# VectorE's program written out for both layers instead of looped over

### Which function is being tuned?

```python
for l in range(DEPTH):                      # DEPTH = 2
    x = x + 0.5 * swiglu(x, g_ffn1[l], w1_gate[l], w1_up[l], w1_down[l])
    y, states = token_mixer(x, ...)         # four head groups, see below
    x = x + y
    x = x + 0.5 * swiglu(x, g_ffn2[l], w2_gate[l], w2_up[l], w2_down[l])

def swiglu(x, g, w_gate, w_up, w_down):
    h = rmsnorm(x, g)                       # g: the norm weights of this layer
    return (silu(h @ w_gate) * (h @ w_up)) @ w_down
# in the mixer: mLSTM gates get the biases c_bi[l], c_bf[l];
# HGRN2 forget gates get a lower bound lb[l], a cumulative softmax over layers
```

### What was edited?

VectorE's loop over layers becomes a Python loop, so that its instructions exist once for each layer, with `l` a constant. The three tiles that held one layer's weights, bounds and biases are gone, and the instructions read the two-layer tiles at a constant place. The loops of VectorE inside each feed-forward part stay, and so do the layer loops of the four other engines.

```diff
-        gcol = sb("gcol", [P, 3 * KC])
-        lb = sb("lb", [P, 2 * H])
-        cb = sb("cb", [H, 2])
...
             def norm(l, k):
                 dve.wait_ge(sem("rstd_ready"), l * 3 + (k + 1))
                 for c in range(KC):
-                    dve.scalar_tensor_tensor(h_T[:, c, :], x_T[:, c, :], gcol[:, k * KC + c:k * KC + c + 1], rstd[:, :],
+                    dve.scalar_tensor_tensor(h_T[:, c, :], x_T[:, c, :], gcols[:, l, k * KC + c:k * KC + c + 1], rstd[:, :],
                                              MUL, MUL).then_inc(sem("h_ready"), 1)
...
-                dve.tensor_scalar(CG(0), sg[0:H, 0, :], cb[:, 0:1], None, ADD)
+                dve.tensor_scalar(CG(0), sg[0:H, 0, :], cbias[:, l, 0:1], None, ADD)
...
-                    dve.tensor_scalar(FD[:, h, :], E1[:, h, :], lb[:, h:h + 1], 1.0, MUL, ADD)
+                    dve.tensor_scalar(FD[:, h, :], E1[:, h, :], lbs[:, l, h:h + 1], 1.0, MUL, ADD)
...
-            with dve.Fori(0, DEPTH) as l:
-                dve.tensor_copy(gcol[:, :], gcols[:, bass.ds(l, 1), :].rearrange("p a n -> p (a n)"))
-                dve.tensor_copy(lb[:, :], lbs[:, bass.ds(l, 1), :].rearrange("p a n -> p (a n)"))
-                dve.tensor_copy(cb[:, :], cbias[:, bass.ds(l, 1), :].rearrange("p a n -> p (a n)"))
-                dve.drain()
+            dve.drain()
+            for l in range(DEPTH):
                 norm(l, 0)
                 ffn(l, 0)
                 stream(l, 0, 0.5)
```

More of the change, by code:

```diff
@@ L1268, in memory_inputs @@
                 dve.wait_ge(sem("w_in_copied"), l * NTK + tk(S_MV, 4))
-                dve.tensor_scalar(CG(0), sg[0:H, 0, :], cb[:, 0:1], None, ADD)
-                dve.tensor_scalar(CG(3), sg[0:H, 1, :], cb[:, 1:2], None, ADD)
+                dve.tensor_scalar(CG(0), sg[0:H, 0, :], cbias[:, l, 0:1], None, ADD)
+                dve.tensor_scalar(CG(3), sg[0:H, 1, :], cbias[:, l, 1:2], None, ADD)
                 dve.drain()
@@ L1368, in forget @@
                 for h in range(H):
-                    dve.tensor_scalar(KD[:, h, :], KD[:, h, :], lb[:, H + h:H + h + 1], None, MUL)
+                    dve.tensor_scalar(KD[:, h, :], KD[:, h, :], lbs[:, l, H + h:H + h + 1], None, MUL)
             def forget_sum(l):
@@ L1407, in hgrn @@
                 level_mask(l, len(LEVELS) - 1)
-                dve.tensor_copy(lbt[:, 0, :], lb[:, 0:H]).then_inc(sem("levels_done"), 1)
+                dve.tensor_copy(lbt[:, 0, :], lbs[:, l, 0:H]).then_inc(sem("levels_done"), 1)
             def end_product(l):
```

### Where does the old version spend its time?

One profiled execution on the slowest core, in us unless ns is written; L12 is line 12 of the kernel. 1 busy time (PEld: TensorE's weight loads), 2 busy tenths in 40 slices (PEclk: granted clock), 3 DMA queues, 4 the chain that ended last, 5 costly groups with the idle time before them and its releaser, 6 DMA issues.

```text
span 1728.3 us, 26008 instructions
## 1 busy us (share of the span) xinstructions
PE 1636.9 (95%) x9152; PEld 1334.2 (77%) x9152; DVE 761.3 (44%) x1444; ACT 331.1 (19%) x896; POOL 211.2 (12%) x265
## 2 busy tenths in 40 slices
PE   6999999999898999999979999999998889999998
PEld 4888885767777778888858888766687777788887
DVE  4444212757568644442134441137465685344411
ACT  1000001433565200000000000014246551000000
POOL 2000000232435000000000000002324440000000
PEclk9999999999899999999989999999998999999999
DMA  8877452311455368784468765432116453687652
GB/s 286 293 239 246 132 176 99 121 56 56 140 138 168 92 195 291 250 275 132 129 202 285 243 213 149 140 121 99 57 56 206 119 143 117 214 272 243 214 160 65
DMA packets 234796, 295.19 MB, mean 171 GB/s; under 512 B 10216, under 2 KB 215320, under 8 KB 230968
## 3 DMA queue, kind: packets, MB, share of 16 engines
q1 hardware_dynamic: 224480, 196.32, 37.8%
q0 software_dynamic: 8608, 95.79, 16.0%
q10 hardware_dynamic: 1592, 1.61, 0.3%
HBM read 287.43 MB, written 73.33 MB: 209 GB/s over the span
## 4 chain that ended last, share of the span: by engine, by line
PE 87%; DVE 4%; ACT 3%; issue 3%; DVEq 2%; DMA 1%; ACTq 1%
PE bank L1807 37%; PE bank L1824 18%; PE bank L1847 7%; PE bank L2203 6%; PE bank L2261 3%; PE bank L1777 3%; PE bank L1853 2%; PE bank L2001 2%; PE bank L1843 1%; PE bank L2063 1%; ACT TM L1013 1%; DMA cst<-in_constants 1%; DVEq L1661 1%; PE bank L2081 0%; PE bank L1951 0%
## 5 line engine op out<-in xcount | busy, mean ns | idle before, releaser
L1807 PE MATMUL bank<-h_T,ring 128*128 128x264 f32 x2816 | 637.7, 390 | 19.0 <-DVE h_T L1115 19.0
L1807 PEld LDWEIGHTS bank<-h_T,ring 128*128 128x128 f32 x2816 | 541.7, 193 | 115.4 <-DVE h_T L1115 21.0
L1824 PE MATMUL bank<-act_T,ring 128*128 128x264 f32 x1408 | 313.9, 386 | 0.0
L1824 PEld LDWEIGHTS bank<-act_T,ring 128*128 128x128 f32 x1408 | 267.5, 190 | 45.8
L1122 DVE TENSOR_SCALAR sg<-sg 128x264 f32<-128x264 f32 x88 | 26.2, 298 | 351.7 <-ACT sg L713 351.7
L1124 DVE RECIPROCAL sg<-sg 128x264 f32<-128x264 f32 x88 | 158.7, 1803 | 6.4
L1847 PE MATMUL bank<-ring,h_T 128*128 128x256 f32 (+2 forms) x512 | 155.4, 459 | 3.2 <-DVE h_T L1115 3.2
L713 ACT ACTIVATE sg<-bank 128x264 f32<-128x264 f32 x88 | 34.4, 391 | 618.8 <-PE bank L1807 618.8
L2203 PE MATMUL bank<-wuk,TM 128*128 128x260 f32 x512 | 137.4, 415 | 0.0
L1847 PEld LDWEIGHTS bank<-ring,h_T 128*128 128x128 f32 x512 | 97.5, 194 | 51.4 <-issue 38.4
L1135 DVE SCALAR_TENSOR_TENSOR x_T<-bank,x_T 128x264 f32<-128x264 f32 x32 | 13.8, 432 | 258.6 <-PE bank L1824 258.6
(11 more groups left out here) (430 smaller groups left out, 1501.7 us busy)
## 6 DMA issues: line engine op xcount, KB each, us to landing
ring<-in_w_gate SPq DMA_DIRECT2D x44, 1024.0 KB, 7.7
ring<-in_w_up SPq DMA_DIRECT2D x44, 1024.0 KB, 10.0
ring<-in_w_down SPq DMA_DIRECT2D x64, 704.0 KB, 6.5
out_s_swa_k<-in_cache_swa_k POOLq DMA_DIRECT2D x16, 2047.0 KB, 10.0
out_s_swa_v<-in_cache_swa_v POOLq DMA_DIRECT2D x16, 2047.0 KB, 15.0
ring<-in_w_in SPq DMA_DIRECT2D x16, 1024.0 KB, 6.5
ring<-in_w_in SPq DMA_DIRECT2D x16, 512.0 KB, 4.7
ring<-in_w_out SPq DMA_DIRECT2D x8, 1024.0 KB, 7.7
```

The source lines that it names most:

```text
L1807: last = pe.matmul(bank(2 * q + g, P, NT), w[:, g, c, q * P:(q + 1) * P], h_T[:, c, :], start=(c == 0), stop=(c == KC - 1))
L1824: last = pe.matmul(bank(4 + m % 2, P, NT), w[:, c, :], act_T[:, c, :], start=(c == 0), stop=(c == FT - 1))
```

### What were the times without the change?

| what | before |
|---|---|
| median of 3 runs | 1729.71 us |
| the profiled execution | 1730.17 us, its span 1728.3 us |
| TensorE matmul busy | 1636.9 us, 95% |
| VectorE busy | 761.3 us, 44%, 1444 instructions |
| ScalarE busy | 331.1 us, 19% |
| chain that ended last | TensorE 87%, VectorE 4%, ScalarE 3%, issue 3%, VectorE's sequencer 2% |

### What was predicted before the run?

The prediction took TensorE, filling 95% of the span, to bound the kernel, with VectorE counting only where TensorE stands still for it. Its terms 9.7 + 1.0 + 2.5 summed to 13.2 us, giving 1716.5 us, expected between 1711.5 and 1722.5.

### Faster or slower?

New time over old: 0.9908, so faster.

The changed kernel takes 1715.09 us (median of 4 runs, 1712.14 to 1717.24) against 1730.82 us for the kernel before in the same comparison (4 runs). The ratio is 0.9908, with a 95% interval of 0.9891 to 0.9926. The profiled execution's span is 1714.0 us against 1728.3 us.

The account below looks back on a forecast made before the run.

Parts of the forecast that it names:

- The boundary: Where the second layer begins: without jump and copies, first matmul at about 868.8 instead of 878.5 us, 9.7 us off.
- the two unnamed pauses: At the layer boundary VectorE stands 5.75 us before its first copy, 5.29 before its third, read as fetching instructions anew.
- The way to no gain: Layer boundary: TensorE's second fetch hidden behind VectorE's, matmuls still near 878 us, about 1727.5 us; within 0.2%: chance 0.06.
- The start: First layer's beginning: it pays for the copies and their drain before h_T; about 1.0 us of that goes.
- The mixers: Both layers' mixers: waits on computed values become waits on constants, estimated at 2.5 us over both layers.
- The forecast's twenty places: Some twenty places like the scores' second addition (0.16 us idle each) that TensorE waits for, estimated at 2.5 us.
- the sum: Boundary 9.7, start 1.0 and mixers 2.5 us, together 13.2 us off the kernel, giving 1716.5 us.

### Why was the prediction right?

**The main cause.** VectorE's jump back to the head of its loop over layers made it wait twice for its own code, 5.9 us ahead of the first copy and 5.2 us ahead of the third; in each pause a packet of instructions landed, 1.7 and 1.6 us before VectorE went on. TensorE stood still for 11.4 us for the norm that follows. Without the loop the way from the last down matmul to the first gate matmul fell from 13.23 to 3.60 us, 9.6 of the 14.3 us by which the span fell. Holding VectorE up at that place with useless work, so that this way was 13.11 us long again, brought back 12.3 us of the 15 to 16 gained.

**The boundary, put at 9.7 us from the two unnamed pauses, read as fetching code after the jump: right, size and cause.** With the loop kept and the copies moved elsewhere, a pause of 5.5 us stayed (1722.7 us). With the loop gone and the copies kept at each layer's head, none was left and the time was 1714.2 us. Three instructions put ahead of the loop of the kernel before moved the second pause from the third copy to the first, and eight removed it (1726.9 us); so the second pause is the wait for the next piece of the code, not the third copy.

**Code in order, and code behind a jump.** Behind the jump VectorE stood still for 5.5 to 5.9 us. The page "Runtime: NRT & Kernel Launch" of the Trainium skill, section "Instruction fetch mechanics", says that code is fetched ahead strictly in order, block by block, and that a taken branch to a block not held stalls until it has come; the traces agree. The second pause, at the next block, was 5.2 us in the kernel before and 5.5 us with three instructions ahead of the loop. On the first pass, in straight code, VectorE idled only 0.5 us there in the kernels with instructions put ahead. The same section of the Trainium skill calls crossing into the next block mostly hidden; the rows agree for straight code, and not right behind a jump.

**The way to no gain, a second fetch of TensorE hidden behind VectorE's: it did not come.** TensorE began its matmuls 0.54 us after VectorE began h_T at 866.06 us. The 1727.5 us that this rival was to give do not follow from the forecast's terms: with 1.0 us at the start and 2.5 us in the mixers still coming off, it would have been about 1726 us.

**The start, put at 1.0 us for the first layer's copies: seen in the traces, not resolved in the times.** The first gate matmul came 1.6 us earlier; VectorE's work ahead of the copies had already begun 0.5 us earlier, which leaves 1.1 us. With the copies put back alone the matmuls began at 23.99 us in place of 22.42, 0.7 us of it again ahead of the copies, but the whole took 1714.2 us against 1715.1.

**The mixers, put at 2.5 us for waits that became constants: the wrong place.** The idle time ahead of the second additions of the scores fell by half, from 0.16 to 0.08 us each, yet the two mixers together fell by only 0.5 us. (The forecast's twenty places at 0.16 us would have been 3.2 us, and not 2.5.) With the waits computed again and no jump, the mixers kept their length to within 0.3 us, and the kernel was still 4.4 us slower (1719.5 us). Its span was 3.5 us longer, in the main by 1.0 us because a DMA arrived later at the start and by 2.8 us in two gate and up phases. One of these, in the first layer's second feed-forward part, took 159.7 to 160.0 us in all five traces with computed waits and 158.4 to 158.5 us in all three with waits on constants. So such waits seem to pay there, through TensorE's clock, and not in the mixers; by what way is not shown.

**What the sum left out is TensorE's clock.** Standing still for 11.4 us, TensorE fell from its higher level (2.4 GHz) to its lower one (1.2 GHz): the granted clock over the boundary was 0.63, and in the first 21.69 us of matmuls behind it 0.91, with 89 matmuls done; after the change it was 1.00 in both, with 97. That is the 1.84 us by which the second layer's first feed-forward part became shorter. The pause put back as work took the clock to 0.87 there. The price did not follow the pause's length: with eight instructions ahead of the loop the way over the boundary was only 7.5 us, and the gate and up phase behind it lost 2.9 us against the changed kernel, where 13.2 us had lost 1.8. The first layer's second feed-forward part also became 1.50 us shorter at a higher clock (0.93 against 0.86 in its first 21.69 us). That the forecast of 1716.5 us came so near is partly luck: these gains, which it did not name, filled the place of the one missing in the mixers.

### What carries over to other kernels?

At a loop's back edge look on every engine for idle time that the profile gives to nothing, ahead of the first instructions of the body; if another engine waits for them, write the loop out or let the edge fall where the engine has slack. A pause of the bottleneck engine costs more than its length when its clock falls in it; read the first matmuls behind the pause as well as the pause. A small idle time ahead of many instructions is worth nothing until the stage that holds them is seen to end earlier.

### What did the runs show of the hardware?

That one jump costs one or two pauses, by where the loop's head lies in the program, was not expected: 5.9 and 5.2 us in the kernel before, 5.5 us alone with eight instructions put ahead of the loop, 5.7 and 5.5 us with three. The place of the second shows even where the code is passed in order: on the first pass, too, VectorE idles shortly there. The timeline at the start, with eight and then with three instructions ahead:

```profile
23.28 0.24 DVE L1726 MEMSET lbt<- 128x4 f32 x2 [0.51 <-issue]
```

```profile
23.10 0.31 DVE L1728 COPY gcol<-gcols 128x24 f32 x1 [0.54 <-issue]
```

In the second of these kernels it is the same instruction that waited 5.53 us after the jump. The short loops inside the feed-forward parts jump back too, eleven passes each, and VectorE's idle time ahead of their first instruction is put down to ScalarE throughout. The cost shown here is that of a jump back over a whole layer.
